# Six products moved from VectorE to GpSimd in a convolution, and a final normalisation cut into column halves

## The chip, the cores and the metric

The program runs on one core of a Trainium2 chip. The metric is the device time of one execution in microseconds (us). The engines of the core are TensorE (PE; PEld is its weight load), VectorE (DVE), ScalarE (ACT), GpSimd (POOL) and SyncE (SP, which here only issues DMA). Everything is float32; a product is made of three float32r products of high and low parts ("hi", "lo").

## The reference

Two transformer blocks over 256 tokens of 1024 features. The change touches the depthwise convolution near the start and the last line:

```python
def conformer_conv(x, norm_g, pw1_w, pw1_b, dw_w, dw_b, ln_g, ln_b, pw2_w, pw2_b):
    a, b = jnp.split(rmsnorm(x, norm_g) @ pw1_w + pw1_b, 2, axis=-1)
    h = a * jax.nn.sigmoid(b)
    h = lax.conv_general_dilated(h, dw_w[:, None, :], window_strides=(1,),
        padding=[(CONV_WIDTH - 1, 0)], ..., feature_group_count=h.shape[-1]) + dw_b   # 31 taps
    h = jax.nn.silu(layernorm(h, ln_g, ln_b))
    return h @ pw2_w + pw2_b

def rmsnorm_2(x, g):
    y = xf * lax.rsqrt(jnp.mean(xf * xf, axis=-1, keepdims=True) + EPS)
    return y * g

# second_block ends:
    x = x + (u * u) @ w_ff2[l]
    return rmsnorm_2(x, ln_f)
```

## The kernel before

The order of work is written out by hand, one instruction stream for each engine, with semaphores between them; there is no scheduler. An engine runs its stream strictly in order.

**Convolution (about 20 to 104 us of the profile).** The 1024 features lie in eight tiles `ft` of 128 partitions. TensorE makes each pair of the first product (`feature_pair("pw1")`), ScalarE the sigmoid (L815), and VectorE `glu_pw1(ft)` (L1297) writes tile `ft` of `u`. Tiles 0 and 1 are convolved on VectorE, 31 taps each (L1367, L1370, alternating between the two tiles). Tiles 2 to 7 are convolved on TensorE (`conv`, L2289; the last two tiles by token halves in `half_conv`, L2326): for each, GpSimd's queue stores `u[ft]` to DRAM (L662), DMAs of SP bring it back in shifted copies, and VectorE builds the stationary blocks `quad_w` (named `act` in the rows) by `quad_weights(n)`, L1326: one product of `quad_taps` and `quad_one` (both `pt` in the rows), each broadcast, 128x1024 elements. Blocks 0 to 4 stand right behind glu 2 to 6 in VectorE's stream, block 5 behind tap 27. Three slots (`RING`) are used in turn, so blocks 3 to 5 wait for `quad_done`.

After glu 7, VectorE's stream goes on: a split of weights (`split`, L1199: low part = raw - high part), taps, block 5, the pivot (L1358), differences from the pivot (`about_pivot`, L1338, squared by ScalarE, L796), sums (L1389, L1392, L1384, L1406). TensorE waits for `tiles_summed` and then for `squares_summed` with column sums (L2342); the places where it would idle hold seven transposes each that nobody reads (`keep_awake(3, 7)`, L2254).

**End (from about 1025 us).** The last product gives four accumulators (token tile t, column half c), in the order (0,0), (0,1), (1,0), (1,1). VectorE adds each to `h` (`add`, L1229). ScalarE squares and sums a token tile of 1024 columns (`h_square`, L722; the accumulator is read out by a second instruction). GpSimd takes the root: `root` adds EPS (L627) and raises to the power -0.5 (L630). VectorE multiplies by root and gain (L2009, 1024 columns), and SP sends the token tile out (L604).

Of the kernel before, what the change touches and what calls it, by code (L numbers as in the profile page):

```python
# [30 lines left out]
ALU = mybir.AluOpType  # L31
# [36 lines left out]
def build_kernel(nc, a, out):  # L68
# [8 lines left out]
    with ctx:  # L77
        def sb(name, shape, dt=F32):
            return ctx.enter_context(nc.sbuf_tensor(name, shape, dt))
# [43 lines left out]
        ptf = pt[:, :, :].rearrange("p a b -> p (a b)")  # L123
        ssq = sb("ssq", [P, 20])
        msq = sb("msq", [P, 20])
        root_diag = sb("root_diag", [P, TT, P])
# [125 lines left out]
        quad_taps_turned = sem("quad_taps_turned")  # L252
        quad_built = sem("quad_built")
        quad_loaded = [sem(f"quad_loaded{i}") for i in range(RING)]
        quad_done = sem("quad_done")
# [23 lines left out]
        acc_done = sem("acc_done")  # L279
        out_ready = sem("out_ready")  # L280
        pre_turned = sem("pre_turned")
        pre_copied = sem("pre_copied")
# [283 lines left out]
        def _(sp):  # L566
# [22 lines left out]
            for c, parts in enumerate(chunks):  # L589
# [10 lines left out]
                for place, src in parts:  # L600
                    sp.dma_start(place(raw[c % RAWS]), src).then_inc(raw_loaded[c % RAWS], 16)
            for t in range(TT):
                sp.wait_ge(out_ready, t + 1)
                sp.dma_start(out[0].rearrange("(t p) n -> p t n", p=P)[:, t, :],  # L604
                             scaled[:, t, :]).then_inc(out_stored, 16)
            sp.wait_ge(out_stored, 32)


        @block.gpsimd
        def _(pool):  # L610
# [10 lines left out]

            def root(k):
# [27 lines left out]
            for m in (dist8, causal):  # L650
# [46 lines left out]
            nc.gpsimd.tensor_tensor(den[:, 5, :], den[:, 4, :], nhalf[:, :], ALU.pow).then_inc(ml_rstd, 1)  # L697
            for k in (CROSS, FF, LAST):
                root(k)


        @block.scalar
        def _(sc):
# [478 lines left out]
            through(last_before(LAST) + 2)  # L1182
            for t in range(TT):
                h_square(LAST, t)


        @block.vector
        def _(ve):
# [123 lines left out]
            for g in range(NQ):  # L1312
# [5 lines left out]
                                       bank[7][:, 0:NQ * KT * ROUNDS]))  # L1318
            link(nc.vector.memset(quad_taps[P - QUAD:P, :, :, ROUNDS - 1:ROUNDS], 0.0))

            def quad_weights(n):

                if n >= RING:
                    ve.wait_ge(quad_done, n - RING + 1)
                shape = [P, NQ, ROUNDS, QUAD]
                nc.vector.tensor_tensor(quad_w[:, n % RING, :, :, :],  # L1326
                                        quad_taps[:, :, CONV_PE[n], :].unsqueeze(3).broadcast_to(shape),
                                        quad_one[:, :].unsqueeze(1).unsqueeze(1).broadcast_to(shape),
                                        ALU.mult).then_inc(quad_built, 1)

# [13 lines left out]
            for j in range(TAPS):  # L1344
                if j in glu_at:
                    glu_pw1(glu_at[j])
                    if glu_at[j] < 7:
                        quad_weights(glu_at[j] - 2)
                    else:
                        through(pw1_chunks[7] + 2)  # L1350
                    if glu_at[j] == 3:
                        ve.wait_ge(pre_turned, 3)
                        nc.vector.tensor_copy(posT[:, :, :].rearrange("p b l -> p (b l)"),
                                              bank[6][:, 0:64]).then_inc(pre_copied, 1)
                if j == 28:
                    quad_weights(5)
                    ve.wait_ge(stat_done, 1)
# [649 lines left out]
            for t in range(TT):  # L2007
                ve.wait_ge(rstd_ready, TT * LAST + t + 1)
                nc.vector.scalar_tensor_tensor(out=scaled[:, t, :], in0=h[:, t, :],  # L2009
                                               scalar=rstd[:, TT * LAST + t:TT * LAST + t + 1], in1=gain_row[:, :],  # L2010
                                               op0=ALU.mult, op1=ALU.mult).then_inc(out_ready, 1)


# [818 lines left out]
```

## Time and profile before

| | us |
|---|---|
| median of 3 runs | 1038.92 (1038.36 to 1040.14) |
| the profiled execution, its own time | 1038.68 |
| its span (first to last instruction) | 1036.9 |
| mean granted TensorE clock | 0.998 of full speed |

The span is what the rows show; what lies around it in the profiled execution's own time is 1.8 us. A row of a timeline gives the start in us from the start of the span, the duration in us, the engine, the line, the operation, what it writes and reads (partitions x elements), how many, and in square brackets the time that the engine sat idle before it and what ended that.

### The profile page before, as it was taken

Reading aid. Unit: us, or ns where it says so; the run is one execution under the profiler, and the core shown is the slowest. Engines: PE = TensorE matmul, PEld = TensorE weight load, DVE = VectorE, ACT = ScalarE, POOL = GpSimd, SP = SyncE. Lnnn points to the kernel's source line nnn. Section 1 sums busy time; section 2 is a strip of 40 time slices with the busy share of each in tenths; the row PEclk is TensorE's granted clock in tenths of the full one; section 3 lists DMA queues with packets and bytes.
Section 4 is the critical chain, followed back from the end, with each engine's and each line's share of the span. In section 5 each row is a group of like instructions: output and inputs, shape, how many; then the busy total and the mean of one; then the engine's idle time right before and its main releaser. Section 6 shows DMA issues by size and latency. Waiting matters only on the chain.

```text
span 1036.9 us, 15940 instructions
## 1 busy us (share of the span) xinstructions
PE 1020.9 (98%) x6452; PEld 875.5 (84%) x6452; DVE 712.0 (69%) x1127; ACT 537.8 (52%) x845; POOL 92.2 (9%) x144
## 2 busy tenths in 40 slices
PE   8999999999999999999999999999999999999997
PEld 8977888888889957888888889999779988888885
DVE  5997876666667696667766678848756456656654
ACT  6336545454554597555545554535655445444442
POOL 4000390000010131000000021000000000000000
PEclk9999999999999999999999999999999999999999
DMA  9964656666636403756766636554245345665631
GB/s 263 251 169 139 194 176 199 203 191 178 200 83 209 164 1 119 225 165 165 217 202 187 204 126 220 174 163 163 82 163 176 110 149 176 191 205 173 199 126 41
DMA packets 189423, 174.72 MB, mean 169 GB/s; under 512 B 13027, under 2 KB 164835, under 8 KB 189350
## 3 DMA queue, kind: packets, MB, share of 16 engines
q1 hardware_dynamic: 187136, 169.53, 53.8%
q10 hardware_dynamic: 1686, 3.41, 1.1%
q8 instruction: 51, 0.84, 0.3%
q0 software_dynamic: 528, 0.77, 0.2%
q14 instruction: 22, 0.18, 0.1%
HBM read 171.76 MB, written 1.93 MB: 168 GB/s over the span
## 4 chain that ended last, share of the span: by engine, by line
PE 87%; DVE 7%; ACT 3%; issue 1%; DMA 1%; POOL 0%; SPq 0%; POOLq 0%; DVEq 0%; ACTq 0%
PE bank L2109 19%; PE bank L2037 15%; PE bank L2039 15%; PE bank L2038 15%; PE bank L2108 9%; PE bank L2105 3%; DVE split_lo L1199 3%; PE bank L2106 1%; DVE xn L1216 1%; ACT xn L754 1%; PE bank L2540 1%; DVE v L1740 1%; PE bank L2061 1%; PE bank L2289 1%; PE bank L2786 1%
## 5 line engine op out<-in xcount | busy, mean ns | idle before, releaser
L1199 DVE TENSOR_TENSOR split_lo<-raw,split_hi 128x2048 fp32r<-128x2048 f32 (+1 forms) x159 | 356.4, 2247 | 142.5 <-ACT split_hi L714 142.1
L714 ACT ACTIVATE split_hi<-raw 128x2048 fp32r<-128x2048 f32 (+1 forms) x159 | 297.5, 1874 | 90.9 <-PE bank L2039 83.7
L2109 PE MATMUL bank<-xn,split_hi 128*128 128x512 f32 x840 | 299.8, 396 | 0.0
L2108 PE MATMUL bank<-xn,split_lo 128*128 128x256 f32 x840 | 234.9, 280 | 0.6 <-DVE xn L1216 0.6
L2109 PEld LDWEIGHTS bank<-xn,split_hi 128*128 128x128 f32 x840 | 157.7, 188 | 32.2
L2108 PEld LDWEIGHTS bank<-xn,split_lo 128*128 128x128 f32 x840 | 158.4, 189 | 7.3 <-DVE xn L1216 1.6
L2037 PE MATMUL bank<-xn,split_hi 128*128 128x256 f32 (+2 forms) x496 | 143.0, 288 | 2.6 <-DVE xn L1216 1.9
L2038 PE MATMUL bank<-xn,split_hi 128*128 128x256 f32 (+2 forms) x496 | 140.1, 283 | 0.0
L2039 PE MATMUL bank<-xn,split_lo 128*128 128x256 f32 (+2 forms) x496 | 140.1, 282 | 0.0
L2037 PE MATMUL bank<-split_hi,ffa_hi 128*128 128x512 f32 x320 | 124.9, 390 | 0.0
L2039 PE MATMUL bank<-split_hi,ffa_lo 128*128 128x512 f32 x320 | 124.5, 389 | 0.0
L2038 PE MATMUL bank<-split_lo,ffa_hi 128*128 128x512 f32 x320 | 124.5, 389 | 0.0
L2037 PEld LDWEIGHTS bank<-xn,split_hi 128*128 128x128 f32 (+2 forms) x496 | 93.9, 189 | 7.2 <-issue 4.1
L2038 PEld LDWEIGHTS bank<-xn,split_hi 128*128 128x128 f32 (+2 forms) x496 | 94.0, 190 | 0.1
L2039 PEld LDWEIGHTS bank<-xn,split_lo 128*128 128x128 f32 (+2 forms) x496 | 94.0, 190 | 0.0
L2037 PE MATMUL bank<-split_hi,xn 128*128 128x512 f32 (+1 forms) x208 | 81.9, 394 | 0.7 <-DVE split_lo L1199 0.3
L2039 PE MATMUL bank<-split_hi,xn 128*128 128x512 f32 (+1 forms) x208 | 79.5, 382 | 0.0
L2038 PE MATMUL bank<-split_lo,xn 128*128 128x512 f32 (+1 forms) x208 | 79.4, 382 | 0.0
L891 ACT ACTIVATE soft<-soft 128x256 f32<-128x256 f32 x44 | 18.2, 418 | 108.0 <-DVE soft L1517 108.0
L2039 PEld LDWEIGHTS bank<-split_hi,ffa_lo 128*128 128x128 f32 x320 | 60.1, 188 | 12.6
L2038 PEld LDWEIGHTS bank<-split_lo,ffa_hi 128*128 128x128 f32 x320 | 60.1, 188 | 12.5
L2037 PEld LDWEIGHTS bank<-split_hi,ffa_hi 128*128 128x128 f32 x320 | 60.1, 188 | 11.0
(342 smaller groups left out, 1273.9 us busy)
## 6 DMA issues: line engine op xcount, KB each, us to landing
raw<-in_ffn_w_in SPq DMA_DIRECT2D x88, 512.0 KB, 5.2
raw<-in_w_ff SPq DMA_DIRECT2D x32, 1024.0 KB, 5.3
raw<-in_ffn_w_out SPq DMA_DIRECT2D x22, 1024.0 KB, 4.9
raw<-in_w_in SPq DMA_DIRECT2D x14, 1024.0 KB, 5.3
raw<-in_w_xkv SPq DMA_DIRECT2D x8, 1024.0 KB, 5.3
raw<-in_a_pw_w SPq DMA_DIRECT2D x12, 512.0 KB, 7.2
raw<-in_a_pw_w SPq DMA_DIRECT2D x4, 1024.0 KB, 9.4
raw<-in_b_w_in SPq DMA_DIRECT2D x4, 1024.0 KB, 7.1
```

The source lines that it names most:

```text
L714: nc.scalar.activation(split_slot[m % SPLITS][0][:, 0:n], raw[c % RAWS][:, 0:n], ACT.Copy).then_inc(split_hi, 1)
L754: x = nc.scalar.activation(xn[0][:, kt, :], bank[n][:, S * (kt % 2):S * (kt % 2) + S], ACT.Copy, scale=vecT[:, g:g + 1])
L891: nc.scalar.activation(softf[:, b], softf[:, b], ACT.Silu).then_inc(gate_act, 1)
L1199: return nc.vector.tensor_tensor(dst, src, hi.bitcast(F32), ALU.subtract)
L1216: x = nc.vector.scalar_tensor_tensor(out=xn[1][:, kt, :], in0=bank[n][:, S * (kt % 2):S * (kt % 2) + S], scalar=vecT[:, g:g + 1], in1=xn[0 ...
L1740: x = nc.vector.scalar_tensor_tensor(out=v[:, ft, :], in0=src, scalar=tap, in1=v[:, ft, :], op0=ALU.mult, op1=ALU.add)
L2037: mm(dst, left[0], right[0], start=start, stop=False)
L2038: mm(dst, left[0], right[1], start=False, stop=False)
L2039: return mm(dst, left[1], right[0], start=False, stop=stop)
L2105: mm(whole, hi, xn_both[:, :, kt, :], start=True, stop=False)
L2108: mm(bank[b][:, 0:S], lo, xn[0][:, kt, :], start=False, stop=False)
L2109: x = mm(whole, hi, xn_both[:, :, kt, :], start=False, stop=kt == KT - 1)
```

## The change

In the convolution `quad_weights` moves word for word from VectorE's stream to GpSimd's. Block n stands there behind the store of `u[2+n]`, block 5 behind block 4. A new semaphore `quad_taps_set` tells GpSimd that `quad_taps` is ready.

At the end, the gain is applied ahead of the root to the low column half of each token tile (`gain_low`, VectorE), and ScalarE multiplies that half by the root; the high halves stay with VectorE (`scale_high`). The sum of squares of token tile 1 is taken in two halves: GpSimd adds EPS to the first one's sum, ScalarE adds the second one's as it takes the square root, and VectorE the reciprocal. The square-root table is loaded ahead by a dummy instruction. Token tile 1 is sent out in two halves, one by SP and one by ScalarE's queue.

```diff
-            for t in range(TT):
-                sp.wait_ge(out_ready, t + 1)
-                sp.dma_start(out[0].rearrange("(t p) n -> p t n", p=P)[:, t, :],
-                             scaled[:, t, :]).then_inc(out_stored, 16)
-            sp.wait_ge(out_stored, 32)
+            rows_out = out[0].rearrange("(t p) n -> p t n", p=P)
+            sp.wait_ge(out_ready, 1)
+            sp.wait_ge(out_act, 1)
+            sp.dma_start(rows_out[:, 0, :], scaled[:, 0, :]).then_inc(out_stored, 16)
+            sp.wait_ge(out_ready, 2)
+            sp.dma_start(rows_out[:, 1, 512:D], scaled[:, 1, 512:D]).then_inc(out_stored, 16)
+            sp.wait_ge(out_stored, 48)
...
+            def quad_weights(n):
+
+                if n >= RING:
+                    pool.wait_ge(quad_done, n - RING + 1)
+                shape = [P, NQ, ROUNDS, QUAD]
+                nc.gpsimd.tensor_tensor(quad_w[:, n % RING, :, :, :],
+                                        quad_taps[:, :, CONV_PE[n], :].unsqueeze(3).broadcast_to(shape),
+                                        quad_one[:, :].unsqueeze(1).unsqueeze(1).broadcast_to(shape),
+                                        ALU.mult).then_inc(quad_built, 1)
+
             for n, ft in enumerate(CONV_PE[0:5]):
                 pool.wait_ge(glu_done, ft + 1)
                 pool.dma_start(u_rows[ft], u[:, ft, :]).then_inc(u_stored[n], 16)
+                if n == 0:
+                    pool.wait_ge(quad_taps_set, 1)
+                quad_weights(n)
+            quad_weights(5)
...
-            for k in (CROSS, FF, LAST):
+            for k in (CROSS, FF):
                 root(k)
+            root(LAST, 1)
+            pool.wait_ge(ss_ready, TT * LAST + 2)
+            nc.gpsimd.tensor_scalar(msq[:, TT * LAST + 1:TT * LAST + 2], ssq[:, TT * LAST + 1:TT * LAST + 2], EPS, None,
+                                    ALU.add).then_inc(last_sum, 1)
...
-            for t in range(TT):
-                h_square(LAST, t)
+            nc.scalar.activation(msq[:, 22:23], eps_col[:, :], ACT.Sqrt)
+            c = TT * LAST
+            last_square(0, slice(0, D), h_part(LAST, 0, 1), ssq[:, c:c + 1])
+            last_square(1, slice(0, 512), h_part(LAST, 1, 0), ssq[:, c + 1:c + 2])
+            sc.wait_ge(gained, 1)
+            sc.wait_ge(rstd_ready, c + 1)
+            nc.scalar.activation(scaled[:, 0, 0:512], scaled[:, 0, 0:512], ACT.Copy, scale=rstd[:, c:c + 1]
+                                 ).then_inc(out_act, 1)
+            last_square(1, slice(512, D), h_part(LAST, 1, 1), ssq[:, c + 2:c + 3])
+            sc.wait_ge(ss_ready, c + 3)
+            sc.wait_ge(last_sum, 1)
+            nc.scalar.activation(msq[:, c + 2:c + 3], ssq[:, c + 2:c + 3], ACT.Sqrt, bias=msq[:, c + 1:c + 2]
+                                 ).then_inc(last_root, 1)
+            sc.wait_ge(gained, 2)
+            sc.wait_ge(rstd_ready, c + 2)
+            nc.scalar.activation(scaled[:, 1, 0:512], scaled[:, 1, 0:512], ACT.Copy, scale=rstd[:, c + 1:c + 2]
+                                 ).then_inc(out_act, 1)
...
-            for t, c in ends(LAST):
-                add(LAST, t, c, r2)
...
+            add(LAST, 0, 0, r2)
+            gain_low(0)
+            add(LAST, 0, 1, r2)
+            add(LAST, 1, 0, r2)
+            gain_low(1)
+            add(LAST, 1, 1, r2)
+            scale_high(0)
+            ve.wait_ge(last_root, 1)
+            nc.vector.reciprocal(rstd[:, TT * LAST + 1:TT * LAST + 2],
+                                 msq[:, TT * LAST + 2:TT * LAST + 3]).then_inc(rstd_ready, 1)
+            scale_high(1)
```

VectorE's stream in the convolution from glu 6 on, before (names as above; `soft` holds the sigmoid, and the pivot):

```order
L1297 SCALAR_TENSOR_TENSOR u<-bank,vecT,soft 128x256 [waits gate_act]
L1326 TENSOR_TENSOR act<-pt 128x1024 [waits quad_done]
L1370 SCALAR_TENSOR_TENSOR v<-u,tapT,v 128x256 [waits conv_link] x10
L1297 SCALAR_TENSOR_TENSOR u<-bank,vecT,soft 128x256 [waits gate_act]
L1199 TENSOR_TENSOR split_lo<-raw,split_hi 128x2048 [waits split_hi]
L1370 SCALAR_TENSOR_TENSOR v<-u,tapT,v 128x256 [waits conv_link] x8
L1326 TENSOR_TENSOR act<-pt 128x1024 [waits quad_done]
L1358 TENSOR_SCALAR soft<-bank 128x256 [waits stat_done]
```

The same piece of the changed kernel:

```order
L1347 SCALAR_TENSOR_TENSOR u<-bank,vecT,soft 128x256 [waits gate_act]
L1407 SCALAR_TENSOR_TENSOR v<-u,tapT,v 128x256 [waits conv_link] x10
L1347 SCALAR_TENSOR_TENSOR u<-bank,vecT,soft 128x256 [waits gate_act]
L1249 TENSOR_TENSOR split_lo<-raw,split_hi 128x2048 [waits split_hi]
L1407 SCALAR_TENSOR_TENSOR v<-u,tapT,v 128x256 [waits conv_link] x8
L1395 TENSOR_SCALAR soft<-bank 128x256 [waits stat_done]
```

The two products are gone from between the glu and the taps and from ahead of the pivot; the rest keeps its order. GpSimd's stream of the changed kernel, which had the five stores in one piece before, behind the building of constants:

```order
L679 DMA u_rows<-u 128x286 [waits glu_done]
L672 TENSOR_TENSOR act<-pt 128x1024 [waits quad_taps_set]
L679 DMA u_rows<-u 128x286 [waits glu_done]
L672 TENSOR_TENSOR act<-pt 128x1024
L679 DMA u_rows<-u 128x286 [waits glu_done]
L672 TENSOR_TENSOR act<-pt 128x1024
L679 DMA u_rows<-u 128x286 [waits glu_done]
L672 TENSOR_TENSOR act<-pt 128x1024 [waits quad_done]
L679 DMA u_rows<-u 128x286 [waits glu_done]
L672 TENSOR_TENSOR act<-pt 128x1024 [waits quad_done] x2
```

Every store now stands behind the product of the tile before. VectorE's stream at the end of the changed kernel (before: four rows of L1229, then two of L2009):

```order
L1279 SCALAR_TENSOR_TENSOR h<-bank,r,h 128x512 [waits acc_done,last_gain_loaded]
L2047 TENSOR_TENSOR scaled<-h,gain_row 128x512 [waits h_ready]
L1279 SCALAR_TENSOR_TENSOR h<-bank,r,h 128x512 [waits acc_done] x2
L2047 TENSOR_TENSOR scaled<-h,gain_row 128x512 [waits h_ready]
L1279 SCALAR_TENSOR_TENSOR h<-bank,r,h 128x512 [waits acc_done]
L2053 SCALAR_TENSOR_TENSOR scaled<-h,rstd,gain_row 128x512 [waits rstd_ready,h_ready]
L2065 RECIPROCAL rstd<-msq 128x1 [waits last_root]
L2053 SCALAR_TENSOR_TENSOR scaled<-h,rstd,gain_row 128x512 [waits rstd_ready,h_ready]
```

The gain's two products stand between the adds, and the last work of 1024 columns has become one of 512 with a reciprocal ahead of it.

## Rows read from the trace of the kernel before

**Rows 1.** The page: busy time of each engine and its share of the span.

```profile
PE 1020.9 (98%) x6452; PEld 875.5 (84%) x6452; DVE 712.0 (69%) x1127; ACT 537.8 (52%) x845; POOL 92.2 (9%) x144
```

**Rows 2.** Windows, 28 to 53 us: busy time (instructions), clock, DMA share.

```profile
28.00:53.00 25.00, 25.00 (x243) 22.95 (x246) 24.81 (x42) 7.80 (x9) 1.69 (x3) 1.00 0.86 238
```

**Rows 3.** Timeline of VectorE, 32 to 69 us: start, duration, instruction, idle before.

```profile
32.43 1.21 DVE L1326 TENSOR_TENSOR act<-pt 128x1024 f32<-128x1024 f32 x1
33.56 2.46 DVE L1370 SCALAR_TENSOR_TENSOR v<-u,tapT,v 128x256 f32<-128x256 f32 x6
...
53.48 0.48 DVE L1297 SCALAR_TENSOR_TENSOR u<-bank,vecT,soft 128x256 f32<-128x256 f32 x1 [0.49 <-ACT soft L815]
...
63.02 0.48 DVE L1297 SCALAR_TENSOR_TENSOR u<-bank,vecT,soft 128x256 f32<-128x256 f32 x1 [0.97 <-ACT soft L815]
...
68.78 0.48 DVE L1297 SCALAR_TENSOR_TENSOR u<-bank,vecT,soft 128x256 f32<-128x256 f32 x1 [0.18 <-ACT soft L815]
```

**Rows 4.** Chain of waits, 68 to 83 us: start, duration, step.

```profile
74.63 1.14 DVE act L1326
...
82.63 0.44 DVE u L1406
```

**Rows 5.** Timeline of TensorE, 81 to 83 us.

```profile
81.38 0.49 PE L2334 MATMUL bank<-soft,mean_w 128*128 128x128 f32 x2
...
81.93 0.93 PE L2254 MATMUL bank<-ident 128*128 128x128 f32 x7
83.11 0.83 PE L2342 MATMUL bank<-mean_w,u 128*128 128x1 f32 x6 [0.25 <-DVE u L1406]
```

**Rows 6.** Timeline of GpSimd and of VectorE, 122 to 155 us.

```profile
122.84 1.21 POOL L676 TENSOR_SCALAR act<-dist 128x384 f32<-128x384 f32 x1
...
150.77 1.27 POOL L676 TENSOR_SCALAR act<-dist 128x384 f32<-128x384 f32 x1
...
154.88 0.29 POOL L677 TENSOR_SCALAR act<-dist8c 128x32 f32<-128x32 f32 x1
...
122.95 2.56 DVE L1199 TENSOR_TENSOR split_lo<-raw,split_hi 128x2048 fp32r<-128x2048 f32 x1 [1.91 <-ACT split_hi L714]
...
150.93 2.59 DVE L1199 TENSOR_TENSOR split_lo<-raw,split_hi 128x2048 fp32r<-128x2048 f32 x1
```

**Rows 7.** Timeline of GpSimd and of VectorE, 307 to 312 us.

```profile
309.73 2.46 POOL L630 TENSOR_TENSOR rstd<-msq,nhalf 128x1 f32<-128x1 f32 x1
...
307.28 4.48 DVE L1199 TENSOR_TENSOR split_lo<-raw,split_hi 128x2048 fp32r<-128x2048 f32 x2
```

**Rows 8.** Timeline of VectorE, ScalarE, GpSimd and SyncE, 1028 us to the end.

```profile
1029.66 0.75 DVE L1229 SCALAR_TENSOR_TENSOR h<-bank,r,h 128x512 f32<-128x512 f32 x1 [0.61 <-PE bank L2039]
...
1032.59 1.28 DVE L2009 SCALAR_TENSOR_TENSOR scaled<-h,rstd,gain_row 128x1024 f32<-128x1024 f32 x1 [0.98 <-POOL rstd L630]
...
1030.45 1.06 ACT L722 ACTIVATE scaled<-h 128x1024 f32<-128x1024 f32 x1 [1.57 <-DVE h L1229]
...
1028.97 0.22 POOL L627 TENSOR_SCALAR msq<-ssq 128x1 f32<-128x1 f32 x1 [171.70 <-ACT scaled L722]
1029.27 0.57 POOL L630 TENSOR_TENSOR rstd<-msq,nhalf 128x1 f32<-128x1 f32 x1
...
1031.63 2.62 SPq L604 DMA_DIRECT2D out<-scaled  x2
```

**Rows 9.** Timelines: nearest rows to the instructions added at the end.

```profile
1019.65 0.69 DVE L1997 SCALAR_TENSOR_TENSOR pt<-soft 128x512 f32<-128x512 f32 x1
...
1020.38 0.63 ACT L1180 ACTIVATE ffa_hi<-pt 128x512 fp32r<-128x512 f32 x1 [1.22 <-DVE pt L1997]
...
6.99 0.29 ACT L772 ACTIVATE msq<-ssq,eps_col 128x1 f32<-128x1 f32 x1
...
7.32 0.17 DVE L1278 RECIPROCAL rstd<-msq 128x1 f32<-128x1 f32 x1 [0.43 <-ACT msq L772]
```

**Rows 10.** Windows after the last matmul: busy times, then the granted clock.

```profile
1033.00:1034.00 1.00, 0.00 (x0) 0.00 (x0) 0.87 (x1) 0.00 (x0) 0.00 (x0) 0.50 0.74 303
```

More of the change, by code:

```diff
@@ L123, in build_kernel @@
         ptf = pt[:, :, :].rearrange("p a b -> p (a b)")
-        ssq = sb("ssq", [P, 20])
-        msq = sb("msq", [P, 20])
+        ssq = sb("ssq", [P, 24])
+        msq = sb("msq", [P, 24])
         root_diag = sb("root_diag", [P, TT, P])
@@ L253, in build_kernel @@
         quad_built = sem("quad_built")
+        quad_taps_set = sem("quad_taps_set")
         quad_loaded = [sem(f"quad_loaded{i}") for i in range(RING)]
@@ L280, in build_kernel @@
         out_ready = sem("out_ready")
+        out_act = sem("out_act")
+        gained = sem("gained")
+        last_root = sem("last_root")
+        last_sum = sem("last_sum")
         pre_turned = sem("pre_turned")
@@ L620, in _, with root @@
                 pool.dma_start(dst, src).then_inc(vecs_loaded_late, 16)
-            def root(k):
-                for t in range(TT):
+            def root(k, rows=TT):
+                for t in range(rows):
                     c = TT * k + t
@@ L1182, in _, with last_square @@
             through(last_before(LAST) + 2)
-            for t in range(TT):
-                h_square(LAST, t)
+            nc.scalar.activation(msq[:, 22:23], eps_col[:, :], ACT.Sqrt)
+            def last_square(t, part, at, dst):
+                sc.wait_ge(h_ready, at)
+                nc.scalar.activation(ptf[:, 1024 * t + part.start:1024 * t + part.stop], h[:, t, part], ACT.Square,
+                                     scale=D ** -0.5, accum_out=dst).then_inc(ss_ready, 1)
+            c = TT * LAST
[14 more added lines that the diff above has]
+                                 ).then_inc(out_act, 1)
+            sc.wait_ge(out_act, 2)
+            sc.dma_start(out[0].rearrange("(t p) n -> p t n", p=P)[:, 1, 0:512], scaled[:, 1, 0:512]
+                         ).then_inc(out_stored, 16)
         @block.vector
@@ L1318, in _ @@
                                        bank[7][:, 0:NQ * KT * ROUNDS]))
[L1319 to L1329, printed above, removed]
+            nc.vector.memset(quad_taps[P - QUAD:P, :, :, ROUNDS - 1:ROUNDS], 0.0).then_inc(quad_taps_set, 1)
             def about_pivot(j):
@@ L1346, in _ @@
                     glu_pw1(glu_at[j])
-                    if glu_at[j] < 7:
-                        quad_weights(glu_at[j] - 2)
-                    else:
+                    if glu_at[j] == 7:
                         through(pw1_chunks[7] + 2)
@@ L1355, in _ @@
                 if j == 28:
-                    quad_weights(5)
                     ve.wait_ge(stat_done, 1)
@@ L2003, in _, with gain_low, scale_high @@
             through(last_before(LAST) + 2)
-            for t, c in ends(LAST):
-                add(LAST, t, c, r2)
             ve.wait_ge(last_gain_loaded, 16)
-            for t in range(TT):
+            low, high = slice(0, 512), slice(512, D)
+            def gain_low(t):
+                ve.wait_ge(h_ready, h_part(LAST, t, 0))
+                nc.vector.tensor_tensor(scaled[:, t, low], h[:, t, low], gain_row[:, low], ALU.mult).then_inc(gained, 1)
+            def scale_high(t):
+                ve.wait_ge(h_ready, h_part(LAST, t, 1))
                 ve.wait_ge(rstd_ready, TT * LAST + t + 1)
-                nc.vector.scalar_tensor_tensor(out=scaled[:, t, :], in0=h[:, t, :],
-                                               scalar=rstd[:, TT * LAST + t:TT * LAST + t + 1], in1=gain_row[:, :],
+                nc.vector.scalar_tensor_tensor(out=scaled[:, t, high], in0=h[:, t, high],
+                                               scalar=rstd[:, TT * LAST + t:TT * LAST + t + 1], in1=gain_row[:, high],
                                                op0=ALU.mult, op1=ALU.mult).then_inc(out_ready, 1)
+            add(LAST, 0, 0, r2)
[9 more added lines that the diff above has]
+            scale_high(1)
         @block.tensor
```

## The prediction

> **What bounds the kernel now.** I read the page first: TensorE is busy for 98% of the span and VectorE for 69% [rows 1]. So most of the span is out of this change's reach, and a gain or loss can only come from stretches where TensorE's next work is released by another engine. Two such stretches are touched.
>
> The first is the convolution. In the windows VectorE is busy for 24.81 of 25 us from 28 to 53 us while TensorE never stops [rows 2]. VectorE's timeline says where it catches its breath: before glu 5, 6 and 7 it waits 0.49, 0.97 and 0.18 us for ScalarE [rows 3], which itself follows TensorE. These 1.64 us are all the slack VectorE has before glu 7, and work taken from it there only makes these waits longer. From glu 7 on it is different: the chain of waits holds the product of block 5 and, at its end, the last sum of squares [rows 4], and TensorE's column sums at 83.11 stand idle for 0.25 us until that sum is there, after seven transposes nobody reads [rows 5]. There VectorE is the bound.
>
> The second is the end. The last matmul releases the last add at 1029.66; then follow ScalarE's square of 1024 columns, GpSimd's root, VectorE's scaling of 1024 columns that ends at 1032.59 + 1.28 = 1033.87, and the store until 1036.9 [rows 8], 3.03 us more.
>
> **The convolution, without sharing.** Six products of 1.21 us leave VectorE; start to start one costs 1.13 (32.43 to 33.56) [rows 3]. The five ahead of glu 7 are worth nothing, since their cover is ScalarE's pace; remove that cover and they would be worth 5.65. Block 5 is worth up to 1.13 on the bound chain. TensorE's filler caps this: only the idle 0.25 is there for certain [rows 5], the transposes' ends are modelled, so between 0.25 and 1.13; I take 0.5.
>
> GpSimd itself is in time. It starts a block behind the store after each glu, and block 5 when its slot is free, which it is before 74.63, where the old product runs without a wait [rows 4]. `half_conv` wants block 5 only a few us ahead of 81.38 [rows 5]. Nothing waits behind a product in GpSimd's stream but the next store, one glu later: 9.5 and 5.8 us in the rows [rows 3].
>
> **The convolution, with sharing.** VectorE's taps read two tiles in SBUF, as does its split. GpSimd's product reads two as well. Does one hold the other up? Rows from elsewhere say yes, both ways. A root on one column is released beside two splits that run from 307.28 to 311.76; it starts at 309.73 and ends at 312.19, after 2.46 us where the same takes 0.57 near the end [rows 7, 8]. The other way: an undisturbed split takes (4.48 + 0.08) / 2 = 2.28 us, 0.08 being the overlap of 1.21 over 1.13 [rows 3, 7]. One that starts 0.11 us behind a GpSimd product of 384 elements takes 2.56, and one 0.16 behind takes 2.59 [rows 6]. So VectorE lost about 0.28 to 0.31 us to 384 elements read, or was let go 0.11 + 0.28 = 0.39 us after GpSimd's start, though that product ran for 1.21. GpSimd thus holds VectorE for its reading, not for its whole duration, and it gets in between two VectorE instructions that follow without a gap (150.77 lies in such a row).
>
> Now the new product reads 2 x 1024 = 2048 elements. Call H what VectorE loses to one. By 0.30 per 384 read it is 1.6; by 0.36 (nearer the let-go time, start-up counted) it is 1.92; if the product is so slow that it reads to its end, it is its whole run. By the one-input rows, 1.17 to 1.27 for 384 and 0.29 for 32, that run is (1.21 - 0.29) / 352 = 2.6 ns an element, so 2.9 us for 1024 [rows 6]. From below, H is 0 if the two never meet. A shorter H than 1.6 would need reads faster than those seen; I take H = 1.92.
>
> The Trainium skill has this as a rule, and it speaks against the change. "SBUF — State Buffer", section "Who interferes with whom", says that a VectorE instruction with two SBUF inputs contends with a GpSimd instruction that reads SBUF, and that the loser blocks fully. The rows above agree on both directions. The page adds that the winner keeps the port for the whole instruction; there the trace differs, since VectorE was let go after a third of GpSimd's run, and the trace decides. "GPSIMD Engine Reference", section 3.1, gives 4497 ns for a two-input sum of 2048 elements, with reads as the limit throughout: an estimate from that page is H near 2.25, and by it the convolution would lose 5.1 us instead of the sum below.
>
> What H costs: each of the six products takes H and gives back 1.13, so e = H - 1.13 = 0.79. Blocks 0 to 2 fall in the stretch without idle time: late by 3 x 0.79 - 0.49 = 1.88 at glu 5. Block 3: 1.88 + 0.79 - 0.97 = 1.70 at glu 6. Block 4: 1.70 + 0.79 - 0.18 = 2.31 at glu 7. Block 5: 3.10 at the column sums. In short, the loss is 6e - 1.64. VectorE's lateness is TensorE's there, one for one, because TensorE has only filler left. What is late next: the store of `u[7]` and its copies (behind glu 7), then ScalarE's squares, all inside the same delay; then the normalisation, where VectorE, ScalarE and TensorE hand each other tiles, and the first split before 104 us. After that TensorE is the bound and carries the delay to the end. Convolution: +3.1.
>
> **The end.** VectorE: add(0,0), gain 0.69 for 128x512 [rows 9], add(0,1) at most 0.1 later since the accumulators come 1.36 apart. The second gain sits between add(1,0), which ends at 1029.05, and add(1,1): from 1029.08 to 1029.77, so add(1,1) starts 1029.69 and ends 1030.44, 0.03 later than now. ScalarE squares token tile 0 as now; GpSimd adds at 1029.01 and begins the root at 1029.31. That root meets the gain product, which reads two SBUF tiles. Without sharing it ends at 1029.88. With it, it ends 0.43 after the VectorE instruction, as 312.19 is after 311.76 [rows 7]: 1030.20.
>
> ScalarE's scaling of (0, low) waits for this root, 0.63 [rows 9], 1030.24 to 1030.87, and behind it in the same stream stands the square of (1, high). That starts at 1030.8 and takes half of 1.06 plus start-up (0.63) and the reading of the accumulator, 0.72 together: 1031.5. Root on ScalarE 0.29, reciprocal 0.17, scaling of 512 columns 0.69 [rows 9], with 0.04 for each hand-over: 1031.83, 1032.04, 1032.77. ScalarE's half ends a little before. The last store is issued at 1032.8 instead of 1033.9: 1.1 us earlier. Without sharing it is 1.4, and if GpSimd loses its add to the gain product too, 0.8. The store itself: the same bytes in two queues, in pieces half as long; the first store starts near 1031.1, so it is not in the way. I take no difference, within 0.3 us either way. The table load for the square root falls in ScalarE's idle time and costs nothing; that cover is several us long. End: -1.1.
>
> **Sum.** +3.1 - 1.1 = +2.0 against the profiled execution's 1038.68 (span 1036.9): 1040.7. The runs' median is 0.24 above this execution, so I set 1040.8. About 0.2%, 2.1 us, is what a measurement of this kernel can tell from no change.
>
> **The rivals.**
> - *VectorE is held for GpSimd's whole run.* For it: six products in a row multiply any H. Against it: 384 elements held VectorE for a third of their run. At H = 2.9 the loss is 6 x 1.77 - 1.64 = 9.0, at H = 2.4 it is 6.0, so +4.9 to +7.9: 1043.8 to 1046.8. It ends clearly slower. It decides from H = 1.94 on, where the sum passes 2.1 us. A gap of more than 3 us in TensorE's work would then add to it: after the last matmul at 1029.66 the granted clock is down to 0.50 from 1033 on [rows 10], the lower of its two levels (1.2 of 2.4 GHz). This is also what the Trainium skill's rule of the whole instruction would do here ("SBUF — State Buffer", "Who interferes with whom"); the chance follows the rows.
> - *The two do not meet, or GpSimd's reads are short (H up to 1.13).* For it: the broadcast inputs hold few distinct elements, 32 and 32 in a block's row, and may be fetched otherwise than a full tile. Against it: rows 6 and 7. Then -0.5 in the convolution and -1.4 at the end: 1037.0. To be faster by 0.2% it needs block 5's whole worth too.
> - *VectorE's slack takes the loss (H from 1.13 to 1.6).* Up to e = 0.27 the waits for ScalarE swallow it, and even at 1.6 the loss is 1.2: net -0.8 to +0.1, 1038.1 to 1039.0.
> - *Reads as seen in the rows (H from 1.6 to 2.3)*, the forecast: +0.1 to +4.3, 1039.0 to 1043.2.
>
> **How the numbers follow.** Forecast 0.50, whole run 0.17, no meeting 0.19, slack 0.14. Slower by over 0.2% means over 1041.0: the forecast's upper half (0.25) and the whole-run case, 0.42. Faster means below 1036.8, less than half of the no-meeting case: 0.08. Within 0.2%: 0.50. The range from 1036.9 to 1043.8 leaves out most of the whole-run case and the lowest tenth of the no-meeting one; the forecast's own range is 1039.0 to 1043.2.
>
> **What the profile of the changed kernel would show.** If right: taps (now L1407) near GpSimd's product that last 2 us and more instead of 0.48; no idle time before glu 5 to 7, glu 7 near 71 us instead of 68.78; idle time of TensorE of some 3 us before the sums at 81 to 86 us; GpSimd's root at the end near 0.9 us instead of 0.57, and the last scaling ending 3 us before the span does. If taps keep 0.40 to 0.48 and glu 7 stays at 68.8, the forecast is wrong and the second rival holds. It would also be wrong if GpSimd never got in between the taps (its products would then last 4 us and more, at no cost to VectorE), if the late chain met slack beyond 83 us that I have not seen, or if the stores in two queues took longer.

## The result: 1043.47 us, 0.43% slower

The changed kernel's median is 1043.47 us (1039.49 to 1048.04, 15 runs) against 1038.83 us (1038.31 to 1040.14, 15 runs) for the kernel before. The ratio is 1.0043, 95% interval 1.0026 to 1.0059. Five of its 15 runs took 1039.49 to 1039.95 us at a mean granted clock of 0.999; the other ten took 1042.48 to 1048.04 us at 0.990 to 0.995, and among these a lower clock goes with a longer time (1042.48 to 1043.47 us at 0.995, 1045.59 to 1046.90 us at 0.992, 1048.04 us at 0.990). The profiled execution took 1043.47 us, with a span of 1041.7 us and a clock of 0.995.

The page of the changed kernel, first part, busy us and share of the span, beside [rows 1]: VectorE has lost three instructions net and yet is busy 4.5 us longer.

```profile
PE 1024.8 (98%) x6452; PEld 878.7 (84%) x6452; DVE 716.5 (69%) x1124; ACT 541.8 (52%) x852; POOL 111.0 (11%) x149
```

VectorE's timeline of the changed kernel, 32 to 82 us (start, duration, instruction, idle before); L1407 are the taps, L1347 is glu:

```profile
32.47 4.41 DVE L1407 SCALAR_TENSOR_TENSOR v<-u,tapT,v 128x256 f32<-128x256 f32 x6
...
39.53 5.46 DVE L1407 SCALAR_TENSOR_TENSOR v<-u,tapT,v 128x256 f32<-128x256 f32 x8
...
47.51 5.98 DVE L1407 SCALAR_TENSOR_TENSOR v<-u,tapT,v 128x256 f32<-128x256 f32 x10
...
55.61 0.47 DVE L1347 SCALAR_TENSOR_TENSOR u<-bank,vecT,soft 128x256 f32<-128x256 f32 x1
56.01 4.83 DVE L1407 SCALAR_TENSOR_TENSOR v<-u,tapT,v 128x256 f32<-128x256 f32 x12
...
63.10 0.49 DVE L1347 SCALAR_TENSOR_TENSOR u<-bank,vecT,soft 128x256 f32<-128x256 f32 x1
63.50 7.27 DVE L1407 SCALAR_TENSOR_TENSOR v<-u,tapT,v 128x256 f32<-128x256 f32 x10
70.69 0.48 DVE L1347 SCALAR_TENSOR_TENSOR u<-bank,vecT,soft 128x256 f32<-128x256 f32 x1
...
73.28 4.90 DVE L1407 SCALAR_TENSOR_TENSOR v<-u,tapT,v 128x256 f32<-128x256 f32 x8
```

The first row answers to the six taps of [rows 3], 2.46 us there and 4.41 here: VectorE lost 1.95 us to one product. The same taps took 3.25 (x8), 4.05 (x10), 4.84 (x12), 4.04 (x10) and 3.25 us (x8) before, so the six rounds lost 1.95, 2.21, 1.93, 0, 3.23 and 1.65 us, 10.97 together. The waits before glu 5, 6 and 7 are gone. Against [rows 3] glu 5 is 2.13 us late, glu 6 is 0.08 late, glu 7 is 1.91 late.

GpSimd's timeline over the same stretch says where each loss falls:

```profile
33.47 1.93 POOL L672 TENSOR_TENSOR act<-pt 128x1024 f32<-128x1024 f32 x1
...
48.49 1.93 POOL L672 TENSOR_TENSOR act<-pt 128x1024 f32<-128x1024 f32 x1
...
56.99 7.83 POOL L672 TENSOR_TENSOR act<-pt 128x1024 f32<-128x1024 f32 x1
...
65.37 1.93 POOL L672 TENSOR_TENSOR act<-pt 128x1024 f32<-128x1024 f32 x1
...
72.01 3.12 POOL L672 TENSOR_TENSOR act<-pt 128x1024 f32<-128x1024 f32 x1 [4.71 <-PE bank L2345]
```

Where the product gets in at once it runs for 1.93 us and VectorE stands for about as long. The fourth did not get in at once: it starts at 56.99 and ends at 64.82, while 12 taps and a split pass at their full pace (4.83 us for the taps). Its cost falls into the next round, which loses 3.23 us to two products.

TensorE's timeline, 79 to 94 us, answers to [rows 5]; the idle time in brackets is what VectorE's lateness makes of it:

```profile
80.62 0.98 PE L2310 MATMUL bank<-ident 128*128 128x128 f32 x7
83.80 0.49 PE L2390 MATMUL bank<-soft,mean_w 128*128 128x128 f32 x2 [2.20 <-DVE soft L1429]
...
84.35 0.93 PE L2310 MATMUL bank<-ident 128*128 128x128 f32 x7
85.53 1.19 PE L2398 MATMUL bank<-mean_w,u 128*128 128x1 f32 x6 [0.25 <-DVE u L1443]
...
89.67 2.36 PE L2382 MATMUL bank<-act 128*32 128x128 f32 x40
```

The column sums start at 85.53 instead of 83.11, 2.42 us late. But their six matmuls take 1.19 us instead of 0.83, and the 40 small matmuls at 89.67 take 2.36 where the same 40 took 1.30 before. The windows, whose last three numbers are the granted clock, the DMA share and GB/s, say why:

```profile
85.00:86.00 1.00, 0.75 (x7) 0.51 (x5) 0.64 (x3) 0.57 (x3) 0.00 (x0) 0.92 1.15 346
...
87.00:92.00 5.00, 5.00 (x71) 3.80 (x70) 1.70 (x6) 0.00 (x0) 0.69 (x1) 0.50 1.01 270
92.00:93.00 1.00, 1.00 (x18) 0.78 (x18) 0.14 (x1) 0.37 (x1) 0.00 (x0) 0.67 0.15 45
93.00:94.00 1.00, 1.00 (x31) 0.80 (x23) 0.88 (x4) 0.79 (x3) 0.00 (x0) 1.00 0.00 0
```

The clock falls to 0.50, the lower of its two levels (1.2 of 2.4 GHz), late in the window from 85 us, and is back before 93. In the kernel before it is 1.00 in the same windows. From the sums' start to the first add at the end it is 945.61 us here (85.53 to 1031.14) and 942.47 before (83.11 to 1025.58): 3.14 us more behind the sums, nearly all of it (3.09) there by 93.69, where a row of column sums stands that was at 88.18 before (5.51 late, 2.42 of it older).

The end, timelines of VectorE, ScalarE, GpSimd and SyncE; they answer to [rows 8]:

```profile
1031.14 0.75 DVE L1279 SCALAR_TENSOR_TENSOR h<-bank,r,h 128x512 f32<-128x512 f32 x1 [3.92 <-PE bank L2095]
...
1034.57 0.71 DVE L2047 TENSOR_TENSOR scaled<-h,gain_row 128x512 f32<-128x512 f32 x1
...
1037.76 0.75 DVE L2053 SCALAR_TENSOR_TENSOR scaled<-h,rstd,gain_row 128x512 f32<-128x512 f32 x1
...
1035.80 0.72 ACT L1221 ACTIVATE scaled<-scaled,rstd 128x512 f32<-128x512 f32 x1 [0.51 <-POOL rstd L637]
...
1037.17 0.29 ACT L1226 ACTIVATE msq<-ssq,msq 128x1 f32<-128x1 f32 x1
...
1034.86 0.85 POOL L637 TENSOR_TENSOR rstd<-msq,nhalf 128x1 f32<-128x1 f32 x1
...
1038.54 0.36 SPq L612 DMA_DIRECT2D out<-scaled  x1
```

From the first add to the end of the last scaling it is 7.37 us (1031.14 to 1038.51), before 8.29 (1025.58 to 1033.87); from the first add to the end of the span 10.56 us, before 11.32. The end gives 0.76 us. So the profiled execution reads +2.42 (convolution) + 3.14 (behind it) - 0.76 (end) = +4.80, and its span is 4.8 us longer (1041.7 against 1036.9).

### The profile page after: what moved, and what is told of

Its sections match the earlier page's. It is cut to its first block, busy times and chain, and to the rows that moved or that the text cites. A ratio compares the mean times of both kernels' runs of the same rounds, so it can differ in the third digit from the quotient of the medians.

```text
span 1041.7 us, 15956 instructions
## 1 busy us (share of the span) xinstructions
PE 1024.8 (98%) x6452; PEld 878.7 (84%) x6452; DVE 716.5 (69%) x1124; ACT 541.8 (52%) x852; POOL 111.0 (11%) x149
## 3 DMA queue, kind: packets, MB, share of 16 engines
HBM read 171.76 MB, written 1.93 MB: 167 GB/s over the span
## 4 chain that ended last, share of the span: by engine, by line
PE 86%; DVE 8%; ACT 3%; issue 1%; DMA 1%; POOL 0%; SPq 0%; DVEq 0%; ACTq 0%
PE bank L2165 19%; PE bank L2093 15%; PE bank L2095 15%; PE bank L2094 15%; PE bank L2164 9%; PE bank L2161 3%; DVE split_lo L1249 3%; DVE v L1407 1%; PE bank L2162 1%; DVE xn L1266 1%; ACT xn L779 1%; PE bank L2596 1%; DVE v L1777 1%; PE bank L2117 1%; PE bank L2345 1%
## 5 line engine op out<-in xcount | busy, mean ns | idle before, releaser
L634 POOL TENSOR_SCALAR msq<-ssq 128x1 f32<-128x1 f32 x17 | 9.6, 565 | 668.0 <-ACT scaled L747 496.2
```

## The experiments

Two questions were open. Is the 3.1 us behind the sums the clock, or does the lateness meet something else? And where did block 5's worth and a third of the end's go? The explanation tested for the first: the idle time of 2.20 us in front of TensorE's sums brings the clock down, and that is the larger part of the loss. Its rival: the lateness itself grows behind 83 us, with the clock as a bystander.

**The two halves apart.** The convolution's part of the change alone, and the end's part alone.

```diff
 # conv_only: the kernel before, and of the change only this part:
+            def quad_weights(n):        # on GpSimd, called behind each store
 # end_only: the kernel before, and of the change only the other part:
+            root(LAST, 1) ... gain_low, scale_high, last_square, the stores by halves
```

> Only the convolution's half of the change; the end is as before. Theory A (the port, then the clock): VectorE loses about 1.95 us to each product of GpSimd, so TensorE waits 2 to 3 us ahead of the column sums, and in most executions the granted clock then falls to half for some us. Time 4 to 6 us over before in the median, with executions spread over several us, and the clean ones 1.5 to 2 us over. Theory B (the end's half is to blame too): the convolution costs 3 us or less and the rest comes with the end's half.

> Only the end's half of the change; the convolution is as before. Theory A: the last store is issued 0.9 us earlier in relation to the first add and lands 0.1 us slower, so 0.7 to 0.9 us less than before (ratio 0.9992), with no spread. Theory B: no gain, or a loss, 0.5 us or more over before.

The convolution half took 1044.78 us (1040.45 to 1045.5, 6 runs): ratio 1.0046, interval 1.0032 to 1.006. The end half took 1038.02 us (1037.84 to 1038.69, 11 runs): ratio 0.9992, interval 0.9984 to 1.0001, -0.81 us by the medians against 1038.83, with an interval that just reaches no change. The loss is the convolution's, and the sum of the halves, +5.95 - 0.81 = +5.1, is the whole's +4.6 within the spread that the first has. Timelines of GpSimd, VectorE and TensorE in the convolution half alone:

```profile
66.83 4.83 POOL L666 TENSOR_TENSOR act<-pt 128x1024 f32<-128x1024 f32 x1
...
70.31 3.50 DVE L1214 TENSOR_TENSOR split_lo<-raw,split_hi 128x2048 fp32r<-128x2048 f32 x1
...
85.96 0.83 PE L2344 MATMUL bank<-mean_w,u 128*128 128x1 f32 x6 [0.24 <-DVE u L1408]
```

Here another product, the fifth, was kept out, and what it cost fell on a split (3.50 us where 2.28 is usual). The sums are 2.85 us late, and from there to the first add it is 2.99 us more than before (85.96 to 1031.42). In the run with more filler, shown next, the fifth product was kept out too (66.36 to 71.20 us), although its streams are those of the changed kernel, where it was the fourth, up to 80 us. So which product is kept out is not fixed by the program.

**The clock.** The whole change, with more of the transposes nobody reads in the place where TensorE idled.

```diff
             half_conv(1, 0)
-            keep_awake(3, 7)
+            keep_awake(3, 25)
```

> The whole change with 25 instead of 7 unread transposes behind half_conv(1, 0), so that TensorE is not idle for the 2 us in which it waits for VectorE. Theory A: the lateness stays at 2 to 3 us but the granted clock holds at full speed through 80 to 95 us; 1039.5 to 1040.5 us in nearly all executions. Rival (the spread comes from the port alone, the clock falls for another reason): the median stays near 1043.5 and the spread of 8 us remains.

It took 1040.23 us (1039.56 to 1040.57, 11 runs), ratio 1.0013, interval 1.0004 to 1.0021. Its TensorE timeline, and the window that was at 0.50:

```profile
80.64 2.95 PE L2310 MATMUL bank<-ident 128*128 128x128 f32 x25
83.78 0.49 PE L2390 MATMUL bank<-soft,mean_w 128*128 128x128 f32 x2 [0.19 <-DVE soft L1429]
...
85.50 0.83 PE L2398 MATMUL bank<-mean_w,u 128*128 128x1 f32 x6 [0.25 <-DVE u L1443]
```

```profile
87.00:92.00 5.00, 5.00 (x117) 4.15 (x110) 2.86 (x11) 2.06 (x6) 0.69 (x1) 1.00 1.07 277
```

The sums start 0.03 us from where they do in the changed kernel, so VectorE is as late as there; what differs at TensorE is that the idle time is filled, and the clock stays at 1.00. The median falls by 1043.47 - 1040.23 = 3.24 us, and the stretch from the sums to the first add (85.50 to 1028.20) by 2.91. So the lateness does not grow behind the sums when the clock holds (942.70 us from there to the first add, 942.47 before), and the rival falls. The clock cost about two thirds of the net loss of 4.6 us, and with TensorE's idle time filled it does not go down. The spread goes with it, from 8.5 us to 1.0.

**What VectorE loses to which GpSimd instruction.** In both probes the kernel before gets one unused GpSimd instruction behind each of five stores, on scratch that nobody reads; nothing is left out. Each was executed once (1045.14 and 1045.59 us, against a median of 1038.86 for the kernel before), and only the rows of the convolution are used.

```diff
                 pool.dma_start(u_rows[ft], u[:, ft, :]).then_inc(u_stored[n], 16)
+                probe(n)   # a: two, one, none, two_dense, one;  b: one, two_dense, two, none, none
 # two: quad_taps x quad_one, broadcast, 128x1024   two_dense: h x h, 128x1024
 # one: h x 1.0, 128x1024                           none: memset 128x2048
```

> The kernel before, VectorE still building all blocks, with one extra GpSimd instruction that nobody uses behind each of the five stores of u: the product itself (two inputs, broadcast), then one input of 1024 elements, then a memset of 2048 elements (no input), then a product of two dense tiles of 1024, then one input again. Theory A (GpSimd holds VectorE for the elements it reads): a tap beside them takes longer by 1.9 to 2.0, 0.8 to 1.0, 0, 1.9 to 2.0 and 0.8 to 1.0 us. Rival (it holds for the whole of its run): one input costs VectorE as much as the instruction lasts, 2.5 to 2.9 us. Rival (the broadcast is what is slow): the dense product costs less than the broadcast one. Any of them may lose to VectorE's next instruction and wait, as one of six did.

> As the run before, in another order: one input, two dense inputs, the product itself, memset, memset. Theory A: 0.8 to 1.0, 1.9 to 2.0, 1.9 to 2.0, 0 and 0 us on a tap; the same numbers at other places. Rival (the place decides, not the reads): the numbers stay with the places of the run before.

GpSimd's and VectorE's timelines of the first probe:

```profile
41.35 2.86 POOL L673 TENSOR_SCALAR qT<-h 128x1024 f32<-128x1024 f32 x1
...
49.00 1.83 POOL L675 MEMSET qT<- 128x2048 f32 x1
...
56.65 2.54 POOL L671 TENSOR_TENSOR qT<-h 128x1024 f32<-128x1024 f32 x1
...
41.61 3.89 DVE L1389 SCALAR_TENSOR_TENSOR v<-u,tapT,v 128x256 f32<-128x256 f32 x8
...
49.16 4.04 DVE L1389 SCALAR_TENSOR_TENSOR v<-u,tapT,v 128x256 f32<-128x256 f32 x10
...
56.86 6.97 DVE L1389 SCALAR_TENSOR_TENSOR v<-u,tapT,v 128x256 f32<-128x256 f32 x12
```

and of the second:

```profile
33.67 2.85 POOL L673 TENSOR_SCALAR qT<-h 128x1024 f32<-128x1024 f32 x1
...
33.78 3.24 DVE L1389 SCALAR_TENSOR_TENSOR v<-u,tapT,v 128x256 f32<-128x256 f32 x6
```

Each row of taps less its time in the kernel before gives the loss:

| GpSimd instruction | elements read | its run, us | VectorE's loss, us (a; b) |
|---|---|---|---|
| memset 128x2048 | 0 | 1.83 | 0; 0, 0 |
| one input, 128x1024 | 1024 | 2.85 to 2.86 | 0.64, 0.78; 0.78 |
| two inputs, broadcast | 2048 | 1.98, 2.00 | 1.66; 1.66 |
| two inputs, dense | 2048 | 2.46 to 2.54 | 2.13; 2.02 |

VectorE's own product, which in this kernel ends 0.2 to 0.3 us after the GpSimd instruction starts, takes 1.20 to 1.22 us in every round as before, so nothing is lost in it. The loss depends on how the instruction reads: the one with the longest run, 2.86 us with one input, costs the least of those that read, and one that reads nothing costs nothing. So GpSimd does not hold VectorE for the whole of any run. In these probes the place matters little: the same kind costs the same within 0.14 us at other places.

The number of elements alone does not give the size, though. Against Theory A, one input and the broadcast product cost less than expected (0.64 to 0.78 instead of 0.8 to 1.0, and 1.66 instead of 1.9 to 2.0). The dense product reads the same 2048 elements as the broadcast one, runs 0.5 us longer and costs 0.36 to 0.47 us more. Among products with two inputs, loss and run go together, with the loss 0.3 to 0.4 us under the run. VectorE's own product stands beside the first 0.2 to 0.3 us of each run here. In the changed kernel taps stand there, and the loss is 1.65 to 2.21 us for a run of 1.93; whether that makes the difference was not tried. That the dense product costs more rules out the second rival, in which the broadcast is what is slow. How long a two-input product holds VectorE, and whether it does so to the end of its run, these rows don't separate.

**Block 5's worth.** VectorE keeps all six products, but makes block 5 where it has time, into a buffer that is unused then, so that only its removal from the bound stretch is tried.

```diff
                         quad_weights(glu_at[j] - 2)
+                        if glu_at[j] == 4:
+                            quad_weights(5)       # into qT, with a semaphore of its own
 ...
-                if j == 28:
-                    quad_weights(5)
```

> The kernel before, with block 5 built by VectorE right behind block 2, into a place of its own in qT (unused there), instead of behind tap 27. Theory A (block 5 alone was worth something, since only it stood on the bound chain, and TensorE's filler caps it): the column sums come 0.3 to 0.7 us earlier and the time is 0.3 to 0.7 us less than before. Rival (the cap is only the filler's idle time): 0.25 us or nothing.

1038.58 us (1038.06 to 1039.81, 11 runs), ratio 0.9997, interval 0.9988 to 1.0005: no gain. Timelines of VectorE, ScalarE and TensorE:

```profile
80.62 0.42 DVE L1340 TENSOR_TENSOR u<-v,soft 128x256 f32<-128x256 f32 x1 [1.19 <-ACT v L790]
...
79.96 0.45 ACT L790 ACTIVATE v<-bank,vecT 128x256 f32<-128x256 f32 x1
...
83.16 0.83 PE L2345 MATMUL bank<-mean_w,u 128*128 128x1 f32 x6 [0.25 <-DVE u L1409]
```

VectorE comes 1.1 us earlier and then waits 1.19 us for ScalarE's copy of tile 5. The sums stay where they were (83.16 against 83.11). A second bound stood right behind the first. How close behind varies: in this execution ScalarE's table load, ahead of the copy, starts at 77.83 us, in the kernel before at 77.16, and in the two traces of the end's half with the convolution unchanged at 77.46 and 77.55. So up to 0.67 us of the wait may be this execution's, and that the early block delays ScalarE is neither shown nor ruled out.

**ScalarE's copy first.** The copy ahead of the load of the next table on ScalarE, alone and with the early block 5.

```diff
+            conv_evac(3)
             nc.scalar.activation(msq[:, 18:19], eps_col[:, :], ACT.Silu)
             square_about_pivot(0)
-            conv_evac(3)
             square_about_pivot(1)
```

> The kernel before, with ScalarE's conv_evac(3) moved ahead of the loading of the Silu table (it stood behind it and behind a square). Theory C (two bounds side by side: VectorE with block 5, and ScalarE's copy of tile 5, which both end near 80 us): alone this gives nothing or up to 0.3 us, because VectorE still reaches the difference for tile 5 at 80.5; the column sums stay within 0.3 us of 83.1. Rival (ScalarE was the bound all along): the sums come 0.5 us or more earlier.

> Block 5 early on VectorE and conv_evac(3) ahead of the table: both bounds moved. Theory C: VectorE's wait of 1.2 us for ScalarE's copy goes, the column sums start 0.4 to 0.7 us earlier (TensorE's transposes then cap it) and the time is 0.3 to 0.7 us less than before. Rival (TensorE's filler is the bound already): no difference from block 5 early alone, 0.25 us or nothing.

Alone 1038.96 us (11 runs; ratio 1.0001, interval 0.9992 to 1.001; the sums at 83.29), with the early block 5 1038.32 us (11 runs; 0.9998, 0.9989 to 1.0007). Neither differs from the kernel before by more than the runs can tell. In the second the sums move, but by 0.17 us only; timelines of VectorE, ScalarE and TensorE:

```profile
81.07 0.69 DVE L1387 TENSOR_TENSOR u<-u 128x512 f32<-128x512 f32 x1 [0.35 <-ACT u L798]
...
77.79 0.47 ACT L790 ACTIVATE v<-bank,vecT 128x256 f32<-128x256 f32 x1 [4.90 <-PE bank L2292]
...
79.68 1.35 ACT L798 ACTIVATE u<-u 128x768 f32<-128x768 f32 x2
...
82.94 0.83 PE L2345 MATMUL bank<-mean_w,u 128*128 128x1 f32 x6
```

The copy comes in time, and now the squares come late by as much: ScalarE computes without a gap from 77.79 on, behind DMA issues that fill its stream until then, and VectorE waits 0.35 us for the squares. TensorE shows no idle time before the sums either, so its own transposes end at about the same time. Of the 1.13 us that block 5 takes on VectorE, 0.17 comes through in this execution. The time is 0.44 us under the kernel before by the medians (1038.76 in this comparison), which the interval does not tell from nothing.

**The end, with the root left alone.** The end's half, with the second gain product moved behind `scale_high(0)`, away from GpSimd's root.

```diff
             add(LAST, 1, 0, r2)
-            gain_low(1)
             add(LAST, 1, 1, r2)
             scale_high(0)
+            gain_low(1)
```

> Only the end's half of the change, with gain_low(1) moved behind scale_high(0), so that no product of two SBUF tiles stands beside GpSimd's root. Theory A: the root takes 0.57 instead of 0.85 us and ScalarE's chain moves up by 0.2 to 0.3 us: 0.2 to 0.3 us less than the end's half alone, 1.0 us less than before. Rival (the root is not what the chain waits for, or the gain product is now late): no difference.

1037.89 us (1037.55 to 1038.39, 11 runs), ratio 0.9989, interval 0.998 to 0.9998. The root and the last scaling in the end's half as changed:

```profile
1029.54 0.85 POOL L636 TENSOR_TENSOR rstd<-msq,nhalf 128x1 f32<-128x1 f32 x1
...
1032.44 0.75 DVE L2051 SCALAR_TENSOR_TENSOR scaled<-h,rstd,gain_row 128x512 f32<-128x512 f32 x1
```

and with the gain product late:

```profile
1029.34 0.57 POOL L636 TENSOR_TENSOR rstd<-msq,nhalf 128x1 f32<-128x1 f32 x1
...
1031.96 0.75 DVE L2051 SCALAR_TENSOR_TENSOR scaled<-h,rstd,gain_row 128x512 f32<-128x512 f32 x1
```

The root takes 0.57 us again. The first adds are at 1025.82 and 1025.62, so from there the last scaling starts after 6.62 and 6.34 us: 0.28 us less, exactly the root's (0.85 - 0.57). The rest of the 0.48 us between the two rows is that one execution reached its first add earlier. The medians move by 0.13 us only, less than they can tell; the root's share rests on the two traces.

**The two together.**

> Block 5 early on VectorE and the end's half with gain_low(1) late, the two that should add up: 1.2 to 1.5 us less than before, 1037.4 to 1037.7 us, without the spread. Rival (they don't add up): 1038.0.

> The two of the run before with the end's half and gain_low(1) late: 1.3 to 1.8 us less than before, 1037.1 to 1037.5 us. Rival: the same as block 5 early with that end, 1037.5.

The early block 5 with this end took 1037.46 us (1036.9 to 1038.16, 11 runs), ratio 0.9986, interval 0.9977 to 0.9995; with ScalarE's copy first as well, 1037.58 us (1037.03 to 1039.34, 11 runs), ratio 0.999, interval 0.9981 to 0.9999. The first has the lowest median of all versions, 1.40 us below the kernel before in the same comparison. 0.97 of that is the end's alone; what the early block 5 adds, 0.43, is less than such runs can tell from nothing; in the two traces the sums start at 82.98 and 82.93 us, 0.13 and 0.18 us earlier than before.

## Why the prediction was right up to the sums and missed what came behind them

- **Where the time landed.** 1043.47 us lies inside the stated range (1036.9 to 1043.8), 0.3 us from its edge, and above the forecast's own range (1039.0 to 1043.2). That it lies inside at all is luck: the term that brought it there is not in the forecast, and seven of the 15 runs took more than 1043.8 us.
- **H, what VectorE loses to one product: right.** Forecast 1.92 us; the six losses sum to 10.97, a mean of 1.83, where each could be read by itself 1.65 to 2.21. The formula holds with it: 6 (1.83 - 1.13) - 1.64 = 2.56, measured 2.42 at the sums, forecast 3.10. The reading of [rows 6], that GpSimd lets VectorE go before its run ends, stands for one input: the product of 2.86 us that costs 0.64 to 0.78 us shows it better than those rows did. The number is partly luck. The same price for each element (0.36 us for 384) gives 0.96 us for that product, too much, and the two-input product's run turned out to be 1.93 us, so a hold for the whole run would have given the same H.
- **The order of the losses: half right.** The prediction expected each product to get in at once, and named the other case as one that costs VectorE nothing. It happened for the fourth (7.83 us): glu 6 was on time instead of 1.70 us late. But the cost was not spared, it came one round later, and at glu 7 the lateness was 1.91 (forecast 2.31).
- **The step that failed: "After that TensorE is the bound and carries the delay to the end".** The step before it, "VectorE's lateness is TensorE's there, one for one", held: the last sum of squares starts 2.42 us late (85.05 against 82.63) and the column sums 2.42 us late. But behind the sums the delay grew by 3.14 us. The cost of TensorE's idle time to its clock was put at nothing, although the forecast expected some 3 us of it: the clock stands only in a rival, and there only for a gap of more than 3 us, taken from the long silence at the program's end [rows 10]. Here the filler of seven transposes left 2.20 us, the clock went to 0.50 behind them, and the price is 3.14 us by the profiled execution and 3.24 by the medians. With the idle time filled the change measures +1.40 us by the medians and +1.9 by the span of the profiled execution (1038.8 against 1036.9); the forecast was +1.9.
- **Block 5 on the bound chain: too high, by a bound not seen.** Taken as worth 0.5 us without sharing (up to 1.13). The cap named was TensorE's filler; the one met first is ScalarE, whose copy and squares are ready just before VectorE needs them: 0 to 0.13 us by the early block 5, 0.17 to 0.18 with the copy moved too. It did not enter the sum, since with sharing VectorE lost more than it gained there.
- **The end: right in its steps, 0.3 us short.** Forecast -1.1, measured -0.76 in the trace and -0.81 by the medians of the half alone. The root took 0.85 us (0.9 forecast) and ended 0.43 us after the gain product, as forecast. ScalarE's scaling took 0.72 instead of the 0.63 of a row without a per-row factor, and VectorE's last one 0.75 instead of 0.69; with some hundredths in the hand-overs the last scaling ends 7.37 us after the first add instead of the forecast's 7.19. From there to the end of the span it is 3.19 us instead of 3.03; the prediction had "no difference, within 0.3 us" for the store.
- **The rivals.** Held for GpSimd's whole run: a broadcast product runs 1.93 us, so here run and hold differ by 0.1 us or so, and only the one-input probe tells them apart: it runs 2.86 us and costs 0.78 at most. This rival was priced with a run of 2.4 to 2.9 us, which was too long. The rule of the Trainium skill ("SBUF — State Buffer", section "SBUF: two separate sides") that the winner keeps the pair for the whole instruction is not what this case's one-input rows show; for two inputs they leave it open. The sentence of the Trainium skill's same page, in the section "Who interferes with whom", that a GpSimd instruction that only writes does not contend agrees, at 0 us for the memset. The 2.25 us estimated from the Trainium skill's "GPSIMD Engine Reference", section 3.1, compares with a run of 1.93 us (broadcast) and 2.46 to 2.54 us (dense). "The two do not meet" and "slack takes it" fall with H. The median of 1043.47 lies just below the whole-run rival's 1043.8 to 1046.8, but for another reason: less lateness, and the clock.
- **Two sums are off, without effect.** 1038.92 + 2.0 is 1040.9, not 1040.8. And the slack rival's lower end, a loss of 0 and the end's -1.1, is -1.1 (1037.8 us), not -0.8.
- **Left open.** Five of 15 runs came out at 1039.49 to 1039.95 us at a clock of 0.999, 0.3 to 0.7 us below the median with the idle time filled. None of them was traced. That GpSimd's products got in at other places there, so that the gap was shorter, would fit; it is not shown.

## What to carry to other kernels

A product with two inputs in SBUF moved from VectorE to GpSimd can cost VectorE more than it saves while its neighbours there read two inputs as well: here 1.13 us saved cost 1.83. Before a move is priced by how late it makes TensorE, count TensorE's idle time in that stretch, since behind one of 2.2 us the clock went down here, which cost more than the lateness (3.1 against 2.4 us); eighteen more filler transposes were the remedy. And before work is taken off a bound engine, look who is ready just before it: here ScalarE was, and of the 1.13 us at most 0.18 came through.

## What the runs showed of the hardware that was not expected

- The granted clock went to half after 2.20 us without a matmul, in a stretch that held 7 transposes before it and 11 matmuls and another 0.25 us of idle time behind it, and stayed there for close to 7 us (within 85 to 93). In the convolution half alone an idle time of 1.80 us in the same place was followed by the same fall (1.00 in the window 85 to 86, 0.50 from 87 to 92). Both probes show it too: behind an idle time of 2.69 us in the first (0.50 in the windows from 88 to 93), and of 2.26 us in the second, where the clock stayed down longest (0.50 from 85 to 94) and the way from the sums to the first add took 945.99 us, the most of all.
- GpSimd may be kept out by back-to-back VectorE instructions for long (7.83, 4.83 and 4.84 us for a product of 1.93) and yet gets in at once in most rounds; what decides is open.
- A GpSimd product of two dense inputs of 128x1024 runs 2.46 to 2.54 us, of two broadcast inputs 1.93 to 2.00, and one with a single input and a constant 2.85 to 2.86, longer than either.
- The three products that were kept out ended 1.72, 1.75 and 1.86 us after the start of a glu (63.10 to 64.82, 69.91 to 71.66 in the convolution half alone, 69.34 to 71.20 with more filler). The glu takes one input from PSUM, so it may be what let them in; that was not tried.
